# Tile 0 of the expert layer: queries and scores of all eight heads ahead of the other tokens' output sums and norm

### What is the reference?

```python
def block(t):                      # t: 128 tokens, 4 such tiles
    q = (t @ wq).reshape(128, 8, 2, 128)
    s = jnp.einsum('tpcd,pckd->tpck', q, sub_keys)     # 8 heads, 2 x 128 keys
    s1, i1 = lax.top_k(s[:, :, 0], 16)
    s2, i2 = lax.top_k(s[:, :, 1], 16)
    cand = s1[..., :, None] + s2[..., None, :]         # 16 x 16 pairs
    cidx = i1[..., :, None] * 128 + i2[..., None, :]
    top, pos = lax.top_k(cand, 16)                     # 16 experts per head
    idx = jnp.take_along_axis(cidx, pos, axis=-1)
    g = jax.nn.softmax(top, axis=-1)
    a = jax.nn.gelu(jnp.einsum('tpkd,td->tpk', u[idx], t))
    return jnp.einsum('tpk,tpkd->td', (g * a), v[idx])
...
x = x + gt2 * peer_ffn(modulate(rms_norm(x, norm2), sh2, sc2), wq, peer_keys, u, v)
```

### What was edited?

Heads 5, 6 and 7 of tile 0 join the queries and scores that go first. Heads 5 and 6 use the weights and keys that their routes need anyway (`SHARED`); heads 2, 3, 4 and 7 have loads of their own (`OWN_KEYS`), and head 7's weights go into the slots of head 4 once its query is done. All eight routes then take 384 tokens instead of three of them 512. `add_rest` of rows 4 to 7, the other tokens' norm and the scaling of the memory stand later in VectorE's order.

```diff
-    FIRST = 5
-    ROUTES = list(range(FIRST, PE_H)) + list(range(FIRST))
+    FIRST = PE_H
+    SHARED = (5, 6)
+    ROUTES = list(range(5, PE_H)) + list(range(5))
+    OWN_KEYS = [2, 3, 4, 7]
...
+            for h in OWN_KEYS[:-1]:
+                load_first(h)
+                own_keys(h, first_keys)
+            own_keys(OWN_KEYS[-1], last_keys)
             for i, h in enumerate(ROUTES):
+                if i == len(SHARED):
+                    sp.wait_ge(first_q, 2 * (4 - 2 + 1))
+                    sp.nop(nofuse=True)
+                    load_first(OWN_KEYS[-1])
                 load_wq(sp, i % 2, 1 + i // 2, h)
...
             first_score(4)
-            out_rest(pe, 3, range(2, KC))
-            for n in range(4, KC):
+            out_rest(pe, 3, range(2, 4))
+            first_query(5)
+            out_rest(pe, 3, range(4, 6))
+            first_score(5)
+            out_rest(pe, 3, range(6, KC))
+            first_query(6)
+            pe.wait_ge(rest_added, 1)
+            out_rest(pe, 4, range(4))
+            first_score(6)
+            out_rest(pe, 4, range(4, KC))
+            first_query(7)
+            pe.wait_ge(rest_added, 2)
+            out_rest(pe, 5, range(4))
+            first_score(7)
+            out_rest(pe, 5, range(4, KC))
+            for n in range(6, KC):
+                add_mem_squares(2 * (n - 6))
                 pe.wait_ge(rest_added, n - 3)
                 out_rest(pe, n, range(KC))
-                if 4 < n < KC - 1:
-                    add_mem_squares(2 * (n - 5))
...
             def choose(t, u):
                 best_keys(t, UNITS[t][u])
                 best_pairs(len(UNITS[t][u]))
-                if (t, u) == (0, 2):
-                    add_rest(KC - 1)
                 experts(t, u, UNITS[t][u])
...
                 if u == 0:
                     add_rest(2)
+                if u == 1:
+                    for n in range(4, KC):
+                        add_rest(n)
                 for j in range(heads[0] * TOPK, (heads[-1] + 1) * TOPK):
                     dot(0, j)
                     if j == P - UNIT_U:
                         token_indices(0)
-                    if j == TOPK // 4 - 1:
+                    if j == 3 * TOPK // 4 - 1:
                         add_rest(3)
-                    if j >= TOPK - 9 and j < TOPK and (TOPK - 1 - j) % 4 == 0:
-                        add_rest(KC - 2 - (TOPK - 1 - j) // 4)
-                    if j == TOPK:
+                    if j == TOPK + TOPK // 2 - 2:
                         dve.wait_ge(rest_rooted, 3)
                         normed(slice(P, T))
-                    if j == 3 * TOPK - 1:
+                    if j == 5 * TOPK - 1:
                         dve.wait_ge(rest_rooted, 4)
                         for k in range(KC):
                             at = ROWS_B["mem_norm"] + k
```

More of the change, by code:

```diff
@@ L1409, in program @@
     mem_squared, mem_summed, mem_scaled = sem("mem_squared"), sem("mem_summed"), sem("mem_scaled")
-    first_w = [sem(f"pe_first_w{h}") for h in range(2, FIRST)]
+    first_w = {h: sem(f"pe_first_w{h}") for h in OWN_KEYS}
+    last_keys = sem("pe_last_keys")
     first_keys, first_q, first_q_out, first_scored, first_s, spot_clear = [sem(f"pe_{x}") for x in ("first_keys", "first_q", "first_q_out", "first_scored", "first_s", "spot_clear")]
@@ L1553, in first_weights @@
     def first_weights(h, side):
-        if h < 2 or h == 4:
+        if h in SHARED:
+            return wslot[:, 2 * SHARED.index(h) + side, :, :]
+        if h < 2 or h in (4, 7):
             return wslot[:, 2 * min(h, 2) + side, :, :]
@@ L1712, in _, with load_first, own_keys @@
             load_keys(1, 1)
-            for h in range(2, FIRST):
+            def load_first(h):
                 for side in range(2):
-                    sp.dma_start(first_weights(h, side), weights(io["wq"], (2 * h + side) * P)).then_inc(first_w[h - 2], 16)
-                sp.dma_start(first_keysT[:, h - 2, :, :], io["keys"][h * P:(h + 1) * P, :].rearrange("p (s k) -> p s k", s=2)).then_inc(first_keys, 16)
+                    sp.dma_start(first_weights(h, side), weights(io["wq"], (2 * h + side) * P)).then_inc(first_w[h], 16)
+            def own_keys(h, landed_at):
+                sp.dma_start(first_keysT[:, OWN_KEYS.index(h), :, :], io["keys"][h * P:(h + 1) * P, :].rearrange("p (s k) -> p s k", s=2)).then_inc(landed_at, 16)
+            for h in OWN_KEYS[:-1]:
+                load_first(h)
+                own_keys(h, first_keys)
+            own_keys(OWN_KEYS[-1], last_keys)
             for i, h in enumerate(ROUTES):
+                if i == len(SHARED):
+                    sp.wait_ge(first_q, 2 * (4 - 2 + 1))
+                    sp.nop(nofuse=True)
+                    load_first(OWN_KEYS[-1])
                 load_wq(sp, i % 2, 1 + i // 2, h)
@@ L1832, in first_query @@
                         weights_in(pe, 2 * h + side, 0)
+                elif h in SHARED:
+                    for side in range(2):
+                        weights_in(pe, 2 * SHARED.index(h) + side, 1)
                 else:
-                    pe.wait_ge(first_w[h - 2], 32)
+                    pe.wait_ge(first_w[h], 32)
                 if h:
@@ L1849, in first_score @@
                     pe.wait_ge(keys_in, 16 * (h + 1))
+                elif h in SHARED:
+                    pe.wait_ge(keys_in, 16 * (SHARED.index(h) + 3))
+                elif h == OWN_KEYS[-1]:
+                    pe.wait_ge(last_keys, 16)
                 else:
-                    pe.wait_ge(first_keys, 16 * (FIRST - 2))
+                    pe.wait_ge(first_keys, 16 * (len(OWN_KEYS) - 1))
                 for side in range(2):
                     pe.wait_ge(first_q_out, 2 * h + side + 1)
-                    keys = keysT[:, h, side, :] if h < 2 else first_keysT[:, h - 2, side, :]
+                    if h in OWN_KEYS:
+                        keys = first_keysT[:, OWN_KEYS.index(h), side, :]
+                    else:
+                        keys = keysT[:, SHARED.index(h) if h in SHARED else h, side, :]
                     mm = pe.matmul(first_s_of(h, side), qT[:, side, h % 2 * P:(h % 2 + 1) * P], keys, start=True, stop=True)
@@ L2674, in _ @@
                 mem_square(n)
-            for n in range(2, KC - 1):
+            for n in range(2, 4):
                 rest_square(n)
-                if n in (3, 5):
-                    mem_square(2 + n // 5)
+                mem_square(n)
             exps(0, 2)
-            rest_square(KC - 1)
+            for n in range(4, KC):
+                rest_square(n)
             rest_roots()
@@ L2687, in _ @@
                     leave_tokens(i)
-                if i in (1, 4):
+                if i in (1, 5):
                     exps(0, 3 + i // 4)
```

### Where does the old version spend its time?

The page is one execution under the profiler, slowest core; times in us unless marked ns, Lnnn a source line. Parts: engine busy times, 40 slices in busy tenths (PEclk is TensorE's granted clock), DMA queues, the critical chain, the costliest instruction groups (busy, mean ns, idle before and its releaser), DMA issues.

```text
span 2928.1 us, 43549 instructions
## 1 busy us (share of the span) xinstructions
PE 2325.6 (79%) x16384; PEld 1723.1 (59%) x16384; DVE 1899.4 (65%) x4221; ACT 942.0 (32%) x1646; POOL 1070.1 (37%) x1029
## 2 busy tenths in 40 slices
PE   7999988865455544655578989767999999999998
PEld 5787876434201100111457877624778899996998
DVE  3666875886475665655897877753444586665665
ACT  4555752210100000000214333423433545455544
POOL 0000003344466666666676756565553000000000
PEclk8999999977688778867788999968999999999999
DMA  7422128688799999999899999988998455551564
GB/s 297 167 100 83 37 81 304 228 318 314 301 367 359 380 352 376 368 355 363 310 409 374 408 408 409 410 340 306 375 404 337 133 168 186 188 185 57 177 191 144
DMA packets 225232, 810.32 MB, mean 277 GB/s; under 512 B 24704, under 2 KB 30720, under 8 KB 223232
## 3 DMA queue, kind: packets, MB, share of 16 engines
q0 software_dynamic: 147456, 536.94, 47.7%
q1 hardware_dynamic: 77568, 270.61, 25.8%
HBM read 805.35 MB, written 2.10 MB: 276 GB/s over the span
## 4 chain that ended last, share of the span: by engine, by line
PE 40%; DVE 15%; DMA 8%; issue 8%; another core or an unknown queue 8%; POOL 3%; ACT 2%; SPq 0%; DVEq 0%; POOLq 0%; ACTq 0%
PE ps L1996 9%; PE ps L1997 9%; PE ps L1998 9%; DMA pe_ring<-in_v,pe_vidx 5%; DVE pe_ring L2833 5%; PE ps L1931 5%; PE ps L1886 3%; DMA pe_ring<-in_u,pe_idx 2%; POOL pe_ring L1818 1%; POOL pe_ring L1824 1%; DVE la_w_lo L2881 1%; PE ps L2075 1%; DVE pe_itop L2756 1%; PE ps L2084 1%
## 5 line engine op out<-in xcount | busy, mean ns | idle before, releaser
L1818 POOL DMA_INDIRECT pe_ring<-in_u,pe_idx x419 | 448.0, 1069 | 321.6 <-DVE pe_dots L2833 144.7
L1931 PE MATMUL ps<-pe_ring,pe_spot 128*32 128x512 f32 x1616 | 398.2, 732 | 201.6 <-DMA pe_ring<-in_v,pe_vidx 112.0
L1824 POOL DMA_INDIRECT pe_ring<-in_v,pe_vidx x404 | 418.8, 1037 | 206.1 <-issue 109.2
L1996 PE MATMUL ps<-la_h_hi,la_w_hi 128*128 128x256 f32 x1696 | 482.1, 284 | 13.0 <-DVE la_h_lo L2886 6.3
L2881 DVE TENSOR_TENSOR la_w_lo<-la_w_raw,la_w_hi 128x1024 fp32r<-128x1024 f32 (+1 forms) x348 | 416.1, 1196 | 94.8 <-ACT la_w_hi L2456 81.5
L1998 PE MATMUL ps<-la_h_hi,la_w_lo 128*128 128x256 f32 x1696 | 476.1, 281 | 0.9 <-issue 0.8
L1997 PE MATMUL ps<-la_h_lo,la_w_hi 128*128 128x256 f32 x1696 | 476.1, 281 | 0.0
L2456 ACT ACTIVATE la_w_hi<-la_w_raw 128x1024 fp32r<-128x1024 f32 (+1 forms) x348 | 359.5, 1033 | 314.7 <-DMA la_w_raw<-in_down 94.2
L1996 PEld LDWEIGHTS ps<-la_h_hi,la_w_hi 128*128 128x128 f32 x1696 | 321.5, 190 | 45.6 <-issue 26.5
L2833 DVE CUSTOM_DVE_ANT_0 pe_ring<-pe_ring,ps 128x1024 f32<-128x1024 f32 x249 | 292.7, 1218 | 59.9 <-DMA pe_ring<-in_u,pe_idx 37.4
L1931 PEld LDWEIGHTS ps<-pe_ring,pe_spot 128*32 128x32 f32 x1616 | 81.0, 124 | 423.8 <-issue 305.4
(11 more groups left out here) (422 smaller groups left out, 3973.9 us busy)
## 6 DMA issues: line engine op xcount, KB each, us to landing
la_w_raw<-in_gate SPq DMA_DIRECT2D x88, 512.0 KB
la_w_raw<-in_up SPq DMA_DIRECT2D x88, 512.0 KB
la_w_raw<-in_down SPq DMA_DIRECT2D x64, 448.0 KB
la_w_raw<-in_a_in SPq DMA_DIRECT2D x40, 512.0 KB
wring<-in_w_in SPq DMA_DIRECT2D x32, 512.0 KB
la_w_raw<-in_down SPq DMA_DIRECT2D x32, 512.0 KB
wring<-in_wq SPq DMA_DIRECT2D x22, 512.0 KB, 8.0
xT<-in_w_mod_rows SPq DMA_DIRECT2D x8, 1024.0 KB, 5.0
```

Source lines behind the costliest of these rows:

```text
L1818: pool.indirect_dma_start(row(n), None, io["u"], bass.IndirectOffsetOnAxis(idx[:, t, j:j + 1], 0)).then_inc(land[GATHERS[n][0]], 16)
L1824: pool.indirect_dma_start(row(n), None, io["v"], bass.IndirectOffsetOnAxis(vidx[:, t % 2, at:at + 1], 0)).then_inc(land[GATHERS[n][0]], 16)
L1931: return pe.matmul(ps[PER * grp:PER * grp + PER, half, :], spot[:, j // TOKENS % 2, grp, lo:lo + PER], row(n)[:, half * 512:(half + 1) * 5 ...
L1996: pe.matmul(slot(n), parts_hi[:, n % SPLIT, i, :], hi[:, k, :], start=first, stop=False)
```

### How long did it take before?

| what | before |
|---|---|
| median of 3 runs | 2932.31 us (2924.73 to 2939.74) |
| the profiled execution | 2929.91 us, span 2928.1 us |
| TensorE matmul busy | 2325.6 us (79%) |
| VectorE busy | 1899.4 us (65%) |
| GpSimd busy | 1070.1 us (37%) |
| HBM read | 805.35 MB, 276 GB/s over the span |
| DMA share, 660 to 680 us | 1.03 |
| DMA share, 760 to 780 us | 0.59 |
| DMA share, 850 to 900 us | 0.95 |

### What did the forecast say?

The prediction took the DMA engines, full from 800 us on, as the bound, so only fetch time won before counts. Terms of +11, -12 and -5 gave about 6 us sooner: 2926 us, range 2908 to 2943 us.

### Faster or slower?

The edit hardly moved the run time (+0.38%).

The changed kernel takes 2945.15 us (median of 27 runs, 2930.4 to 2958.65), the kernel before 2932.31 us (27 runs, 2924.0 to 2948.95). The ratio is 1.0038, with a 95% interval of 1.0024 to 1.0052: slower, by about 11 us by the ratio and 12.8 us by the medians. The profiled execution took 2952.89 us, with a span of 2951.0 us. That is 23 us more than the profiled execution before, so not all of the distance between the two traces is the change: executions of one kernel lie up to 28 us apart. The totals hardly move: VectorE is busy 1899.5 us against 1899.4, HBM reads are 806.53 MB against 805.35, which is the extra weights and keys of head 7.

A forecast was written before the change was run, and what follows sets the result against it.

The forecast's parts named there:

- What decides: Ahead of VectorE's dot after dot 96: the turned indices, behind TensorE's last route, decide; VectorE waited 23.75 us for them.
- VectorE 5 to 8 us sooner at dot 96: VectorE's dots: waits removed, less 8 us given back by four sums, net dot 96 reached 5 to 8 us sooner.
- the burst sooner with it: Row fetches some 7 us ahead end their burst sooner and the last routes follow: -5 us in the sum.
- The 7.43 us ahead of heads 4 and 5: VectorE's wait of 7.43 us before choosing heads 4 and 5, hanging on the first route, is removed.
- The four sums in a row: Behind VectorE's third choice, four sums wait for TensorE's last output piece, giving back an estimated 8 us.
- The start of the routes: On TensorE, three more queries with scores and the later norm start the routes about 11 us later than 535 us.
- the prediction's sum: At the path to the turned indices: +11 - 12 - 5, about 6 us sooner.
- The gain of narrower routes: On TensorE, three routes' queries shrink from 15.42 towards 10.49 us, their scores too, returning about 12 us.
- Carried to the end: After the indices, the full DMA stretch carries the gain of about 6 us to the kernel's end.
- The other side's way: One more route left when the burst ends: indices, dots, fetches and memory's products about 12 us later, 2944 us.

### Why was the prediction wrong?

The main cause of the measured loss of about 11 us (ratio 1.0038) is that three more heads go through TensorE and ScalarE ahead of the last output pieces of the other 384 tokens, and that VectorE falls behind by it. By its dot behind the choice of heads 4 and 5 VectorE is 13.3 us late, and so is the row fetch that this dot releases (593.42 instead of 580.15 us); the first sum of `v` rows is 13.3 us late too (794.35 instead of 781.06 us). With the extra heads alone the kernel took 2948.91 us against 2936.94 (ratio 1.003), with the moved sums and norm alone 2939.34 against 2936.94 (1.0006).

- **What decides was named rightly.** The prediction said that VectorE reaching dot 96 sooner ends nothing by itself, that the last route and the turning of the indices behind it decide, and that the last routes follow the end of a burst of fetches. In all nine kernels the last stall of TensorE ended within 2.3 us of the moment at which GpSimd issued the last fetch of that burst, and the indices turned 3.6 to 21.0 us behind the stall.
- **VectorE 5 to 8 us sooner at dot 96, and the burst sooner with it: this step failed.** VectorE finished the dots ahead of dot 96 at 709.9 us instead of 684.7, 25.2 us later, and TensorE's last stall ended at 713.06 instead of 689.83 us, 23.2 us later; the prediction had put this term at -5 us. The 7.43 us ahead of heads 4 and 5 did go. In their place came 22.27 us for the row of the held fetch and 17.02 us for the late exponentials of the last pair. The row buffer of the 12th fetch holds the first heads' keys and comes free only when all of them are scored, so GpSimd waited 31.1 us. The diff shows it: the wait counts scored heads, and the number went from five to eight. The four sums in a row, for which the prediction gave back 8 us by its own estimate, waited for nothing in the changed kernel; with the held fetch let go, the last two of them waited 8.8 us.
- **Taking those two waits away gave nothing back.** With the keys' buffer later in the ring and the exponentials one route earlier, the kernel took 2943.68 us against 2928.87 (ratio 1.0045). VectorE then waited 19.8 us for TensorE's output pieces instead of 22.27 us for the row, and finished the dots ahead of dot 96 at 698.0 us, still 13.3 us late; the indices turned at 720.9 us against 708.2 before.
- **The start of the routes was mis-sized too: predicted 11 us later, measured 26.5.** The 11 us were three queries of 3.73 us; the scores (0.6 us a head) and the six dots ahead of the norm (1.14 us each) were named and not added. TensorE's last output piece was 11.5 us later (531.2 against 519.7), and from there to the first route it took 15 us more, as VectorE's sums came late. With the moved sums and norm alone the routes started 6.8 us later, with the extra heads alone 20.7 us.
- **But the start of the routes does not add up with the rest, as the prediction's sum had it.** What counts at the indices is when the last stall ends and how much is left behind it. With the held fetch let go in the changed kernel, the routes started 10.3 us sooner (551.3 against 561.6) and the indices turned 2.3 us later.
- **The gain of narrower routes was predicted as 12 us; as work it is 9.1.** TensorE was busy 107.9 us from the first route to the indices instead of 117.1. The work left behind the last stall shrank from 18.3 to 6.4 us, but that is not the width: the routes left there take 384 tokens in both kernels, and with the burst ending later one route more was through ahead of it.
- **Carried to the end: right in size.** In the kernel before, with one fetch held until 513 us, VectorE's dots, the routes and the first sum came 16 to 17 us later, and the time rose by 16.8 us (2953.03 against 2936.2, ratio 1.0072, 1.0045 to 1.0099). That full DMA engines are what carries it was not tested.
- **The other side's way** was given 2944 us, near the measured 2945.15, but in the changed kernel it did not happen: less, not more, of the routes was left when the burst ended. That the number is near is luck. The mechanism is real, though. With the exponentials one route earlier the stall ended 9.2 us sooner than in the changed kernel and a whole route more was left (21.0 us instead of 6.4); the indices turned 5.3 us later and the kernel took 2957.64 us against 2936.2.

In the prediction's own terms, what was measured at the indices is +23.2 us for the end of the burst and -11.9 us for what was left behind it, +11.3 us in all; 13.3 us at the first sum of `v` rows, and 12.8 us between the medians.

What stays open is how the 13.3 us of VectorE split between the held fetch and TensorE's longer way, since taking the hold away brought a new stall of ScalarE. A kernel with eight heads first and neither was not tried. Why the last stall ends where it does is not shown either; that the fetches carry the delay rests on one trace of each kernel, in which the way from the fetch behind heads 4 and 5 to the turned weights is 200.0 to 203.3 us. The ratio with both waits away (1.0045, 1.0026 to 1.0065) can't be told from that of the change itself.

### What carries over to other kernels?

When work is moved ahead to feed a hungry stage sooner, count what is pushed back on the same engine, and follow that to the end: here tile 0's queries were made sooner, while the output pieces that VectorE needs between its dots came later, and with them the dots, the fetches (13.3 us) and the routes (26.5 us). When a count such as "the first five" becomes eight, look up every wait that uses the count; a buffer may be held by it. Ask of each wait which other one ends just behind it: with the hold of 31 us and the wait of 17 us both removed, nothing came back. And where an engine stands still until a burst ends, add up the end of the burst and what is left behind it, not the start of the work ahead of it.

### What did the runs show of the hardware?

While a burst of row fetches fills the DMA engines, ScalarE and TensorE can stand still for nothing that the profile names. From 690 to 713 us, with the DMA engines at 1.03 and 409 GB/s, ScalarE copied once and TensorE did nothing, and ScalarE's copy came 26.23 us after its previous instruction, with its input ready by 689.2 us. In the memory's products TensorE does one matmul every 1.4 to 2.8 us from 741 to 773 us, with the DMA share at 1.02 to 1.03 and no wait that the profile shows, and then 103 in 14.5 us, starting some 7 us after GpSimd issued the last fetch of that burst; its timeline in the changed kernel:

```profile
770.76 0.37 PE L2341 MATMUL ps<-wring,memT 128*128 128x128 f32 x1 [2.43 <-issue]
772.17 0.37 PE L2341 MATMUL ps<-wring,memT 128*128 128x128 f32 x1 [1.04 <-issue]
773.58 14.50 PE L2341 MATMUL ps<-wring,memT 128*128 128x128 f32 x103 [1.03 <-issue]
```

So fetches that come sooner may not be free. Taking the 31 us hold away let more fetches run between 480 and 510 us (DMA share 0.82 instead of 0.34), ScalarE stood 13.8 us there, and TensorE's output pieces ended 10 us later (541.3 against 531.2). That the fetches cause these stalls is argued from the times falling together; no run took the fetches away with all else the same.
